# Hybrid decoder layer on eight cores: values of the first sequence pair gathered beside the second pair's keys, four tokens at once, and one even list of filler matmuls

**Profile.** The page is one execution under the profiler, slowest core; times in us unless marked ns, Lnnn a source line. Parts: engine busy times, 40 slices in busy tenths (PEclk is TensorE's granted clock), DMA queues, the critical chain, the costliest instruction groups (busy, mean ns, idle before and its releaser), DMA issues.

```text
span 1613.2 us, 22219 instructions; the slowest of 8 cores (1567.6 to 1613.2 us)
## 1 busy us (share of the span) xinstructions
PE 1338.8 (83%) x6723; PEld 530.6 (33%) x6852; DVE 781.1 (48%) x1249; ACT 740.0 (46%) x970; POOL 528.2 (33%) x475
## 2 busy tenths in 40 slices
PE   3999988887757787899677767986676999999998
PEld 2444333222212222233222224432232444444443
DVE  5764478677435677676434356322121344112132
ACT  3321377786567787988667445200010222111111
POOL 1000467675425555665455202223343000000000
PEclk9888799998778899999889779998888999999999
DMA  9621455564755755567699737469999443434121
GB/s 217 135 81 53 131 173 179 158 208 138 176 116 151 247 186 204 174 221 236 140 179 196 169 101 198 109 150 188 164 169 174 96 157 112 83 61 73 27 104 66
DMA packets 74776, 238.07 MB, mean 148 GB/s; under 512 B 9302, under 2 KB 9558, under 8 KB 70438
## 3 DMA queue, kind: packets, MB, share of 16 engines
q0 software_dynamic: 48960, 145.41, 43.5%
q1 hardware_dynamic: 25702, 91.24, 15.9%
HBM read 280.15 MB, written 34.74 MB: 195 GB/s over the span
## 4 chain that ended last, share of the span: by engine, by line
PE 50%; DMA 25%; issue 9%; POOL 6%; DVE 5%; ACT 3%; SPq 1%; DVEq 0%; ACTq 0%; POOLq 0%; another core or an unknown queue 0%
PE ps L974 17%; DMA arena<-cache_k,arena 11%; PE ps L979 10%; DMA arena<-cache_v,arena 9%; PE ps L927 6%; PE ps L952 4%; POOL arena L1604 4%; PE ps L913 3%; PE ps L955 2%; PE ps L1029 2%; DMA arena<-w_m 2%; DVE arena L1284 1%; PE ps L1012 1%; POOL arena L1548 1%; DMA arena<-x1s 1%
## 5 line engine op out<-in xcount | busy, mean ns | idle before, releaser
L974 PE MATMUL ps<-arena 128*128 128x512 bf16 (+1 forms) x1721 | 325.6, 343 | 2.5 <-issue 0.5
L952 PE MATMUL ps<-arena 128*128 128x512 bf16 x744 | 194.8, 404 | 46.9 <-DMA arena<-w_m 33.7
L1106 ACT ACTIVATE arena<-ps,arena 128x1024 f32<-128x1024 f32 (+1 forms) x160 | 165.3, 1033 | 118.1 <-PE ps L1012 64.5
L1232 ACT ACTIVATE arena<-ps 128x512 f32<-128x512 f32 (+1 forms) x110 | 56.3, 512 | 345.5 <-PE ps L974 345.4
L974 PEld LDWEIGHTS ps<-arena 128*128 128x128 bf16 x1760 | 148.3, 99 | 176.7 <-issue 20.3
L1133 ACT ACTIVATE arena<-ps,arena 128x1024 bf16<-128x1024 f32 (+1 forms) x160 | 165.8, 1036 | 66.1 <-PE ps L1030 64.6
L1284 DVE TENSOR_REDUCE arena<-arena 128x16 f32<-128x1024 f32 x128 | 155.3, 1214 | 70.6 <-POOL arena L1604 69.9
L1488 DVE TENSOR_TENSOR arena<-ps,arena 128x512 bf16<-128x512 f32 (+1 forms) x110 | 62.3, 583 | 253.2 <-PE ps L974 247.4
L1604 POOL TENSOR_TENSOR arena<-arena 128x1024 f32<-128x1024 f32 x64 | 150.7, 2355 | 86.2 <-DMA arena<-cache_k,arena 84.2
L1548 POOL DMA_INDIRECT arena<-cache_v,arena x128 | 122.5, 957 | 165.0 <-PE ps L939 132.3
L1548 POOL DMA_INDIRECT arena<-cache_k,arena x128 | 142.5, 1113 | 97.2 <-DVE arena L1284 72.7
(11 more groups left out here) (143 smaller groups left out, 1500.2 us busy)
## 6 DMA issues: line engine op xcount, KB each, us to landing
arena<-w_gu POOLq DMA_DIRECT2D x22, 1024.0 KB, 9.3
arena<-wmb SPq DMA_DIRECT2D x24, 768.0 KB, 6.2
arena<-x SPq DMA_DIRECT2D x32, 512.0 KB, 8.4
arena<-x1s SPq DMA_DIRECT2D x32, 512.0 KB, 5.1
x1s<-arena SPq DMA_DIRECT2D x16, 512.0 KB, 5.1
y<-arena SPq DMA_DIRECT2D x16, 512.0 KB, 2.9
arena<-w_m POOLq DMA_DIRECT2D x24, 256.0 KB, 6.4
wmb<-arena SPq DMA_DIRECT2D x8, 768.0 KB, 4.7
```

The source lines that it names most:

```text
L952: return pe.matmul(out, w[:, off + n, :], rhs[:, n, :], start=st, stop=sp_)
L974: return pe.matmul(out[:, 0:nn], w[:, 0 if kd == "fg" else 1, n, (f % 2) * 128:(f % 2) * 128 + 128], h2[:, n, c0:c0 + nn], start=st, stop=sp_)
L1106: act.activation(e_t[s % 2][:, :, cols(s):512], pz(s)[:, :, cols(s):512], AF.Exp, bias=sbb[:, h:h + 1]).then_inc(e_made, 1)
```

**Old kernel.**

- time, median of 3: 1602.58 us (1600.68 to 1671.99)
- profiled execution, its own time: 1614.78 us
- its span (slowest core, core 2): 1613.2 us
- spans of the eight cores: 1567.6 to 1613.2 us
- PE, DVE, ACT, POOL busy: 83%, 48%, 46%, 33%
- chain that ended last: PE 50%, DMA 25% (cache_k 11%, cache_v 9%), issue 9%, POOL 6%
- DMA queue of GpSimd (q0): 145.41 MB, 43.5% of 16 engines' span
- GpSimd's gathers: 128 of cache_k, 128 of cache_v

**Computes.**

```python
h = rms_norm(x, norm_mix)
q, k, v, b_gate, c_gate, x_conv, g_att, g_conv = split_projection(h, w_in)
# prompt: causal stick-breaking attention over its own keys
# samples: the same with keys and values read from a paged cache
z = einsum('bqhd,bkhd->bhqk', q, k) * HEAD_DIM ** -0.5 + bias
log_beta, log_1m = log_sigmoid(z), where(mask, log_sigmoid(-z), 0)
w = where(mask, exp(log_beta + suffix_sum(log_1m)), 0)
o_att = einsum('bhqk,bkhd->bqhd', w, v)
y_conv = b_gate * conv3(c_gate * x_conv)
m = sigmoid(g_att) * (o_att @ w_att_out) + sigmoid(g_conv) * (y_conv @ w_conv_out)
x = x + m @ w_o
x = x + (silu(rms_norm(x) @ w_gate) * (rms_norm(x) @ w_up)) @ w_down
y = rms_norm(x, norm_final)
```

**Change tried.** Three things are changed together. First, values are gathered four tokens at a time (32 gathers for a pair instead of 64), with an index list of their own. Pair 0's values get two buffers that lie in the query and output tiles, pair 1's get the three key buffers. Second, the order of the samples' work: pair 0's value groups are put out on every second step once the last `A` group of merge 0 has been put out, beside pair 1's keys; pair 1's softmax and values follow its keys at once, one item per step. Third, from block 1 on the fillers are one list (`proj(2)`, `proj(3)`, merges 0, 1, 2), spread evenly over all remaining attention steps; the loads of `wo` go behind those of `wm`. Some query and output tiles move to free the two buffers.

```diff
-        od_t = qb_t
-        NV = 6
-        vch = [kch[i // 2].bitcast(BF16)[:, (i % 2) * 1024:(i % 2) * 1024 + 1024] for i in range(NV)]
...
+        vbuf = [[t.rearrange("p a b -> p (a b)") for t in (qT[1], oT[0])], [kch[i].bitcast(BF16) for i in range(3)]]
+        q_home = [qT[0], qT[1], qT[0], oT[2]]
+        o_home = [oT[0], oT[1], qT[0], oT[1]]
...
+            if c == 3:
+                return proj_in_order(c)[:-4] + [("g", "q", 3, n) for n in range(1, 4)] + [("g", "kt", 15)]
...
-        dec += [("K", 1, ch) for ch in range(NCH)] + [("Kend", 1)] + samples_v(0)
-        dec += soft_steps(1) + samples_v(1)
+        dec += [("K", 1, ch) for ch in range(NCH)] + [("Kend", 1)] + soft_steps(1) + samples_v(1)
+
+        val0 = samples_v(0)
...
-                    fill += proj(2) + [("i", "wm", 0, 0)] + [e for e in proj(3) if e[1] != "q"]
-                elif c == 2:
-                    fill += [("g", "q", 3, n) for n in range(4)]
-                    fill += [("i", "wm", 0, 1), ("i", "wm", 0, 2), ("i", "wo")] + merge(0)
-                else:
-                    fill += merge(1) + merge(2)
+                    m0 = merge(0)
+                    own = m0.index(("i", "sg", 0, 0)) + 1
+                    fill += proj(2) + [("i", "wm", 0, 0)] + proj(3) + [("i", "wm", 0, 1)] + m0[:own]
+                    fill += [("i", "wm", 0, 2)] + m0[own:] + merge(1) + merge(2)
...
             if trickle:
                 emit(*trickle.pop(0))
+            elif wo_pieces:
+                emit(*wo_pieces.pop(0))
...
-            give(rate(starts[c + 1] - 3 - s), True)
-            if c < 2 and s + 2 == starts[c + 1]:
+            give(rate((starts[1] if c == 0 else NS) - 3 - s), True)
+            if c == 0 and s + 2 == starts[c + 1]:
...
+            if val0 and s % 2 == 0 and number_of_groups("A", 0) == 8:
+                sample_item(val0.pop(0))
             if dec[0][0] != "K":
+                if dec[0] == ("soft", 1, 5):
+                    while val0:
+                        sample_item(val0.pop(0))
                 sample_item(dec.pop(0))
-                if dec[0][0] == "V" and s % 2 == 0:
-                    sample_item(dec.pop(0))
...
-                    j = key[1] * NCH + 2 * key[2] + n // 2
-                    if n % 2 == 0:
-                        pe.wait_ge(v_land[j % NV], 16 * (j // NV + 1))
-                    tk = (2 * key[2] + n // 2) * TK + n % 2
+                    pr, q = key[1:]
+                    nb = len(vbuf[pr])
+                    if n == 0:
+                        pe.wait_ge(v_land[pr][q % nb], 16 * (q // nb + 1))
+                    tk = 4 * q + n
...
+            cv4 = cv_in.rearrange("(a b) n -> a (b n)", b=2)
...
-                    gather(vch[j % NV], v_land[j % NV], cv_in, pr, ch)
+                    if q >= nb:
+                        pool.wait_ge(*done("V", pr, q - nb))
+                    pool.indirect_dma_start(
+                        out=vbuf[pr][q % nb], out_offset=None, in_=cv4,
+                        in_offset=bass.IndirectOffsetOnAxis(ap=idxv[:, pr, q:q + 1], axis=0),
+                    ).then_inc(v_land[pr][q % nb], 16)
```

More of the change, by code:

```diff
@@ L113, in bank_b16 @@
             return PB[i].bitcast(BF16).rearrange("p (a b) -> p a b", a=a)
+        TK = 2
+        NCH = 128 // TK
         K = 1024
@@ L120, in build_program @@
         WQ = top.sub(24 * K)
+        idxv = top.take([128, 2, NCH // 2], I32)
         big = top.cur
@@ L145, in build_program @@
         ptab = CON.take([128, 2], I32)
-        qtok = CON.take([NM + ND, 512])
+        od_t = CON.take([128, 512])
+        qtok = od_t[0:NM + ND, :]
         csb = CON.take([128, 4, ND, 2])
@@ L157, in build_program @@
         stat = [CON.take([128, 4]) for _ in range(4)]
-        TK = 2
-        NCH = 128 // TK
         z_t = DEC.take([128, 8, 128])
@@ L300, in open_group, with number_of_groups @@
             on_bank[b] = key
+        def number_of_groups(kd, c):
+            return sum(k[:2] == (kd, c) for k in group_no)
         def whole(*key):
@@ L350, in proj, with proj_in_order @@
         def proj(c):
+            if c == 3:
+                return proj_in_order(c)[:-4] + [("g", "q", 3, n) for n in range(1, 4)] + [("g", "kt", 15)]
+            return proj_in_order(c)
+        def proj_in_order(c):
             out = []
@@ L422, in build_program @@
         trickle = []
+        wo_pieces = []
         def trickle_until(item):
@@ L435, in give @@
                     trickle.extend(("wm", 0, e[3], j) for j in range(3))
-                    fill.pop(0)
-                elif e[0] == "i" and e[1] == "wo":
-                    trickle.extend(("wo", j) for j in range(8))
+                    if e[3] == 2:
+                        wo_pieces.extend(("wo", j) for j in range(8))
                     fill.pop(0)
@@ L456, in give @@
                         elif key[:2] == ("O", 0):
-                            trickle_until(("wo", 7))
+                            while wo_pieces:
+                                emit(*wo_pieces.pop(0))
                         open_group(key)
@@ L497, in sample_item @@
             elif it[0] == "lead":
-                for j in range(NV):
-                    emit("vg", it[1], j)
+                for q in range(len(vbuf[it[1]])):
+                    emit("vg", it[1], q)
             elif it[0] == "V":
                 whole(*it)
-                for j in (2 * it[2] + NV, 2 * it[2] + NV + 1):
-                    if j < NCH:
-                        emit("vg", it[1], j)
+                if it[2] + len(vbuf[it[1]]) < NG:
+                    emit("vg", it[1], it[2] + len(vbuf[it[1]]))
             elif it[0] == "odT":
@@ L729, in build_program @@
         carried, factor_made, mv_scaled = sem("carried"), sem("factor_made"), sem("mv_scaled")
+        idxv_made = sem("idxv_made")
         idx_made, k_multiplied, kv_multiplied, k_reduced = (sem("idx_made"), sem("k_multiplied"), sem("kv_multiplied"),
@@ L732, in build_program @@
         k_land = [sem("k_land%d" % i) for i in range(3)]
-        v_land = [sem("v_land%d" % i) for i in range(NV)]
+        v_land = [[sem("v_land%d%d" % (pr, i)) for i in range(len(vbuf[pr]))] for pr in range(2)]
         zb_made, e2_made, s2_made, pf_made, tot_made, w2_step, ew_made, wz_made, wz_zeroed = (
@@ L933, in one @@
                 if kd == "V":
-                    j = key[1] * NCH + 2 * key[2] + n // 2
-                    if n % 2 == 0:
-                        pe.wait_ge(v_land[j % NV], 16 * (j // NV + 1))
-                    tk = (2 * key[2] + n // 2) * TK + n % 2
+                    pr, q = key[1:]
[3 more added lines that the diff above has]
+                    tk = 4 * q + n
                     return pe.matmul(out[32 * n:32 * n + 32, :], wz_all[:, tk * 16:tk * 16 + 32],
-                                     vch[j % NV][:, (n % 2) * 512:(n % 2) * 512 + 512], start=True, stop=True)
+                                     vbuf[pr][q % nb][:, n * 512:n * 512 + 512], start=True, stop=True)
                 if kd == "odT":
@@ L950, in one @@
                     off = {"G": 0, "H": 8, "A": 16, "B": 20}[kd]
-                    rhs = {"G": hT[c % 2], "H": hT[c % 2], "A": oT[c % 3], "B": ycT[c % 2]}[kd]
+                    rhs = {"G": hT[c % 2], "H": hT[c % 2], "A": o_home[c], "B": ycT[c % 2]}[kd]
                     return pe.matmul(out, w[:, off + n, :], rhs[:, n, :], start=st, stop=sp_)
@@ L1002, in att_z @@
                     pe.wait_ge(*drained("q", c, 3))
-                q = qT[c % 2]
+                q = q_home[c]
                 if is_meta(s):
@@ L1184, in act_program @@
                     act.wait_ge(zb_made, pr + 1)
-                    if pr == 1:
-                        act.wait_ge(*done("V", 0, NG - 1))
                     act.activation(s2_t, z_t, AF.Exp).then_inc(e2_made, 1)
@@ L1311, in soft @@
                     dve.wait_ge(wz_zeroed, 1)
+                    if pr == 1:
+                        dve.wait_ge(*done("V", 0, NG - 1))
                     dve.tensor_copy(wz[0:64, :, 0:8], s2_t[0:64].rearrange("p h t -> p t h"))
@@ L1366, in drain @@
                     else:
-                        if c >= 2 and n == 0:
-                            dve.wait_ge(z_done, starts[c - 1])
-                        dve.tensor_scalar(qT[c % 2][:, n, :], out, 0.125, None, ALU.mult).then_inc(up, 1)
+                        if c == 2 and n == 0:
+                            dve.wait_ge(z_done, starts[1])
+                        dve.tensor_scalar(q_home[c][:, n, :], out, 0.125, None, ALU.mult).then_inc(up, 1)
                 elif kd == "xc":
@@ L1436, in drain @@
                     dve.wait_ge(factor_made, k + 1)
+                    if c == 2 and hq == 0:
+                        dve.wait_ge(z_done, starts[3])
                     if c == 3 and hq == 0:
-                        dve.wait_ge(*done("A", 0, 7))
+                        dve.wait_ge(*done("A", 1, 7))
```

(24 more changed lines are left out.)

**Forecast.** Three stages, each with another limit: DMA in the feed-forward and pair 0 value stretches, DMA just full beside pair 1's keys, GpSimd no limit. 1602.6 - 52 - 17 - 12 + 30 = 1552 us, between 1518 and 1596.

**Outcome.** Change in run time: -0.69%.

The changed kernel takes 1591.95 us (median of 20 runs) against 1603.47 us for the kernel before (20 runs): a ratio of 0.9931, 95% interval 0.9906 to 0.9956. It is faster by 0.7%, some 11 us, where 50 us were forecast. The ratio compares undisturbed executions only; in a few others of either kernel the cores of one die ran at a lower clock and took some per cent longer. The profiled execution took 1590.76 us; its slowest core, core 4, has a span of 1589.2 us.

What follows compares the result with a forecast made beforehand.

Steps and rivals of the forecast that it cites:

- the feed-forward part: Feed-forward stretch from 1100 to 1262 us, DMA engines full: about 19 of 32 value groups leave, 52 us gained.
- from the keys' end to it: DMA-bound stretch from 783 to 925 us: eight lighter softmax steps, 19 value groups instead of 32, 17 us gained.
- the merge weights: TensorE's waits for w_m, 33.7 us: they shrink with weights asked for earlier in one list, about 12 us gained.
- beside the keys: Pair 1's key stage, 279 us: added values make the DMA engines just full, keys land later, some 30 us lost.
- The rival that I named: Pair 1's key stage: keys land in 8.8 us (70 us), with GpSimd held 100 us; 1634 us; slower by over 2%: 0.12.

**Why the prediction was wrong.**

The direction was right, the size was not: 50 us faster was forecast, 11 us was measured. The time, 1592 us, still lies inside the stated range of 1518 to 1596 us, but the change came out within 2%, which had been given a chance of 0.18. The main cause is the price of gathering and multiplying the first pair's values beside the second pair's keys: I put it at 30 us, all of it for DMA engines that would be just full, and those steps (73 to 136 of 164) took 349.3 us instead of 275.7 us, 74 us more. Without pair 0's value groups (all but two left out) they took 299.3 us and the kernel ran at 0.951 of the time before, instead of 0.993. The value groups thus cost 50 us in that stage alone. Of the other 24 us, 15 appear with the even filler list alone in the kernel before (290.8 us).

Term by term, forecast against measured: the feed-forward part -52 and -60 us, from the keys' end to it -17 and -32 us, the merge weights, mostly needed ahead of the keys, -12 us against +5 us up to step 73, beside the keys +30 and +74 us.

**The feed-forward part: right, and a little more.** The step was: take most of pair 1's values out of a stretch in which the DMA engines are full, and it shrinks by 52 us. Fourteen of the 22 gate-up passes went from 174.8 to 115.1 us, 60 us. TensorE's waits for values in this part went from 46.5 us (core 2, before) to 0.8 us (core 4, after). TensorE also got its clock back:

```profile
core 2: us, PE busy (x) PEld busy (x) DVE busy (x) ACT busy (x) POOL busy (x), PEclk, DMA share, GB/s
1086.00:1260.00 174.00, 126.51 (x554) 50.66 (x564) 36.80 (x55) 16.72 (x28) 61.56 (x76) 0.84 1.01 170
```

That is the stretch before the change, granted clock 0.84 and DMA share 1.01; after it the clock is 0.96, in 116 us, and the DMA share 0.94, now mostly weights.

**From the keys' end to the feed-forward part: right in kind, under-sized.** 17 us were forecast for fewer value groups in these steps; the stretch up to the first gate-up pass went from 234.4 to 202.5 us, 32 us. Of that, 27 us fall to the attention steps that were priced (136 to 163, from 163.3 to 136.4 us), and up to 7 of the 27 belong to the even list, with which alone these steps took 156.5 us.

**The waits for merge weights: wrong.** I counted 12 us gained because one list asks for w_m earlier. The even list alone, in the kernel before, made it 1.2% slower (ratio 1.0124). Between steps 50 and 136 TensorE's wait for w_m fell only from 29.1 to 20.7 us (core 4), and a new wait of 17.0 us for w_o came up, whose pieces now go out only in steps with no piece of w_m and are forced out just ahead of their first use. I read the first wait's row and did not follow what the new order did to the load behind it. In the changed kernel, loading w_o in every step took that wait away and gave at most some 6 us, as the loads then delayed w_m.

**Beside the keys: the amount of DMA work was right, what I made of it was wrong.** I reckoned 102 us of DMA work for the values, after taking off 32 us of other traffic that I read from no row, so that this came out near is partly luck. The DMA share went from 0.65 of 276 us to about 0.79 of 349 us, which is 96 us more. But the engines weren't full, so this could not be what stretched the stage to that length. Keys landed in a median of 6.8 us instead of 5.7 us (core 1). With each value gather cut from 8 KB to 512 B for a partition, and all its waits kept, the stage was only 12.5 us shorter. The bytes therefore cost about 12 us; my 30 us was too much for them, and it was the only term. This is the step that failed: the waits between engines that a value group brings to this stage stood in the sum at nothing.

**What was missing: where a value group stands in the list.** Every engine walks the same list in order. A value group (four matmuls with one gather's values, and their addition) stood at the end of a step, behind the filler matmuls and behind the scores of the step after next, which wait for ScalarE. Its addition on VectorE stands ahead of the next key sum, and the PSUM bank that it takes is one of three that the fillers and the attention outputs take in turn. The Trainium skill, PSUM — Partial Sum Buffer, Engine vs sequencer instructions, says that the queues of ScalarE, VectorE and GpSimd are strict FIFO; the trace agrees, with 24 waits and 23.4 us of VectorE standing at that addition until TensorE had done the value matmuls (core 4, beside the keys). With the group put ahead of the fillers, and not a byte or an operation fewer, the kernel ran at 0.9755 instead of 0.9931 of before, 28 us faster; VectorE's waits for the value matmuls fell from 23.4 to 12.5 us and for the merge matmuls from 29.2 to 6.7 us. Over steps 73 to 145 that is 27 of the 64 us that value groups cost there (404.1 us with them, 340.1 us without); their bytes account for 14, VectorE's additions for about 6. The remaining 17 us were not taken apart: the parts were measured one by one and need not add up. The turn of the three banks was not tried by itself, as this kernel uses all the others for attention, and so it isn't shown whether the addition's place in VectorE's order or the bank's turn carries the 27 us. Nor was TensorE's own work for the groups: their matmuls took 12.0 of its 266.0 us of busy time beside the keys (core 4), which the sum had left out of this stage as well.

One piece of the changed kernel's timeline shows how a late drain goes round (core 4; start, us, engine, line; at the end the idle time before it and what ended it). L1442 is the addition of a value group and L958 its matmuls, L1648 a value gather, L1293 a key product, L1301 a key sum, L1288 an attention output, L971 the merge matmuls and L1472 their drain, L1031 the scores, which L1125 reads:

```profile
694.25 0.69 DVE L1442 TENSOR_TENSOR arena<-ps,arena 128x512 f32<-128x512 f32 x1 [1.51 <-PE ps L958]
694.86 1.21 DVE L1301 TENSOR_REDUCE arena<-arena 128x16 f32<-128x1024 f32 x1
...
695.99 1.21 DVE L1293 TENSOR_TENSOR arena<-arena 128x1024 f32<-128x1024 f32 x1
...
697.99 0.69 DVE L1288 TENSOR_TENSOR arena<-ps,arena 128x512 f32<-128x512 f32 x1 [0.17 <-DVE ps L1284]
698.59 0.68 DVE L1472 TENSOR_SCALAR arena<-ps 128x512 f32<-128x512 f32 x1
...
699.42 2.29 PE L971 MATMUL ps<-arena 128*128 128x512 bf16 x5 [3.43 <-DVE arena L1472]
...
702.83 1.11 ACT L1125 ACTIVATE arena<-ps,arena 128x1024 f32<-128x1024 f32 x1 [4.49 <-PE ps L1031]
...
705.84 0.69 DVE L1472 TENSOR_SCALAR arena<-ps 128x512 f32<-128x512 f32 x1 [5.44 <-PE ps L971]
...
708.24 0.94 POOL L1648 DMA_INDIRECT arena<-cache_v,arena  x1 [6.09 <-PE ps L958]
```

VectorE stands 1.51 us at a value group's addition, works 0.69 us on it, and then runs without a stop through the key sum, the key product and an attention output to the drain; so the group sets that drain back by up to 2.2 us. TensorE stands 3.43 us until this merge bank has been drained; then ScalarE stands 4.49 us for scores, VectorE 5.44 us for the next merge matmuls, GpSimd 6.09 us at a value gather. Each of the four has further work in its list.

**The rival that I named fell too.** Its first part was that keys would land as late as values did, in 8.8 us; they landed in a median of 6.8 us (core 1). Its second part was that GpSimd, held in order behind the value groups, sends the keys' gathers late. GpSimd did stand 50.7 us at the value gathers. With each of them one step later these waits went away, the wait for the key sum at the key gathers rose from 33.6 to 64.6 us, and the time stayed at 0.9936 of before. The wait was long but was not a cause.

**What to carry to other kernels.**

Where engines walk one list, work moved under another stage can cost more than its bytes and its busy time: price the handoffs, and ask at each one which engine's next item stands behind it. Put an item where its producer and its drain are both due anyway; here moving two lines of the list-building code was worth 28 us, more than twice the net gain of the whole change. And a long wait in the table is a suspect, not a cause: move it away, and look whether the time moves or the wait merely changes its name.

**What the runs showed of the hardware.**

Half as many gathers of the same values (64 of 8 KB for each partition instead of 128 of 4 KB) did not lessen the DMA work. The page of the changed kernel, in the order queue, packets, MB and share of 16 engines' span:

```profile
q0 software_dynamic: 39744, 145.41, 43.4%
```

Before it were 48960 packets, the same 145.41 MB and 43.5%. What shrank besides the packets is GpSimd's busy time, from 528.2 to 465.9 us (slowest cores); GpSimd's own work was 6% of the chain that ended last before and 4% after, so there was little to gain by it.

The granted TensorE clock fell after a short stop. On core 4, before the 3.43 us stop told above, during the matmuls behind it, and after:

```profile
690.00:696.00 6.00, 5.77 (x29) 1.68 (x29) 4.30 (x7) 6.00 (x8) 5.05 (x4) 1.00 0.99 300
699.00:704.00 5.00, 4.58 (x11) 0.99 (x11) 1.40 (x2) 1.11 (x1) 2.58 (x2) 0.50 0.78 187
705.00:709.00 4.00, 4.00 (x22) 1.26 (x22) 2.74 (x4) 3.65 (x5) 0.77 (x1) 1.00 0.24 89
```

That is 2.4, 1.2 and 2.4 GHz; five merge matmuls took 2.29 us at the lower level, seven 1.69 us at the upper one. The clock of the whole key stage was 0.94 before, 0.85 after, 0.91 without the value groups and 0.88 with them ahead of the fillers (core 4). TensorE was idle in it for 42 of 272 us before, 88 of 354 us after and 61 of 300 us without the value groups.
